# A mixture-of-experts kernel: the first layer's second modulation rows formed in another stage, and the last expert's rows sent by plain transfers awaited in the next stage

## The chip, the cores and the metric

The kernel runs on one core of one Trainium2 chip. The metric is the device time of one execution in microseconds; the time of a kernel is the median of its runs. Everything is float32.

## The reference, cut to what matters

A first block of two layers (l = 0, 1) and then a second block of one layer work on x, 1024 tokens by 1024 features. A layer of the first block, cut to what the change touches:

```python
mod = silu(c) @ w_ada[l] + b_ada[l]                  # six rows of 1024
sh1, sc1, gt1, sh2, sc2, gt2 = split(mod, 6)
h = rms_norm(x, norm1_g[l]) * (1 + sc1) + sh1
o = concat([attention(h), conv_group(h)])            # 4 heads; 31-tap depthwise convolution of 512 channels
x = x + gt1 * (o @ w_out[l])
h = rms_norm(x, norm2_g[l]) * (1 + sc2) + sh2
x = x + gt2 * expert_choice_ffn(h, w_router[l], w_gate[l], w_up[l], w_down[l])
```

In expert_choice_ffn each of 16 experts takes the 128 tokens with the highest affinity for it, computes silu(h @ w_gate) * (h @ w_up) @ w_down for them, weighs the result and adds it to the rows of those tokens. A token may be taken by several experts. The second block reads the x that comes out.

## The kernel before, in words

**Stages.** Each layer of the first block has three stages, and all engines meet at a barrier between two of them: the mixing (mix_one, L618), the output projection with the router (out_projection_one, L1307) and the experts (experts, L1973). Each stage is written out by hand as one instruction list per engine: TensorE (PE), VectorE (DVE), ScalarE (ACT), GpSimd (POOL) and SyncE (SP), which issues the plain DMAs. The engines wait on semaphores. The scope objects `stage` (L125) and `Together` (L134) clear their semaphores and put the barrier when they end.

**Modulation.** The six rows of mod are formed from 1024 by 1024 matrices. A piece is one 128 by 1024 part of such a matrix, 512 KB, eight to a row of mod. SP loads a piece into a slot (`Modulation.load`, L227; from the first reuse of a slot on it waits until the piece before has been added), and VectorE adds it (`Modulation.add`, L240). For the gate rows (2 and 5) it adds up products in an accumulator, which TensorE sums over the partitions (`total`, L261). For the shift and scale rows (0, 1, 3, 4) one SCALAR_TENSOR_TENSOR of 128 by 1024 with the condition's row gives one column of `mods` (L247). `add_bias` (L277) adds b_ada.

**Mixing, first layer.** The mod object of the first layer has 32 pieces: rows 2 and 5 and then 3 and 4 (L4242), four slots in `arena_b`. VectorE's program (L1181 on) has slots to fill beside its own work: `fill(n)` (L1112) gives n instructions, two of three a piece while there are pieces, else a tap of the convolution (`tap`, L1092; SCALAR_TENSOR_TENSOR of 128 by 1024, 124 taps in all). The order is nine early pieces, gate(0), fill(10), gate(1), fill(5), for each of the eight latent tiles three or four more, and later fills that hold taps alone. The 32 attention units follow (L1282): TensorE makes the scores (L885, L889), VectorE takes the maximum (L1286), ScalarE the exponential, VectorE the division by the sum (L1296), TensorE turns the probabilities (L898) and multiplies them with the values (L910). The taps that are left are spread over the units: one in each of the first five, then

```python
some = 1 if u < FIRST_UNITS else left // (N_UNITS - u)      # L1291
```

and six after the last unit (L1299). In the kernel before that makes two a unit and three in the last.

**Output projection.** VectorE starts with the gains of the second norm from row 4 (L1886), describes and normalises the eight channel tiles (L1784 to L1792), then waits for the product of tile 0, multiplies it with gate 1 and adds it to x (`whole_tile`, L1806 and L1802). TensorE's list is fixed (L1583 to L1672): tile 0's product, then m6(0), `constants_row` (L1571, sixteen matmuls in the records of L1575, the router's product with shift row 3), m2(0), the turn of tile 0, m5(0) and so on. GpSimd forms differences of weights and tokens for the block products (L1393, L1389). SP loads four tiles of x and the router, and then stores rows and loads further tiles in order (L1377).

**Experts.** TensorE multiplies, VectorE weighs the result `ye` (L2423), GpSimd gathers each expert's token rows from n_rows by indirect DMA (L2081) and sends `ye` with an indirect DMA that adds in memory to x_rows (L2106), each after the one before has landed. The last expert's result goes as two halves of 512 columns, so that the first leaves while TensorE makes the second (L2429, L2111); `halves` holds their indices. Then GpSimd waits until all have landed (L2113), and the stage ends. The next stage begins with SP's loads of x_rows (L680 in the second layer, L3103 in the second block).

Of the kernel before, what the change touches and what calls it, by code (L numbers as in the profile page):

```python
# [10 lines left out]
F32 = mybir.dt.float32  # L11
# [112 lines left out]
@contextmanager  # L124
def stage(nc, *names):  # L125

    with ExitStack() as held:
        sems = [held.enter_context(nc.semaphore(n)) for n in names]
        yield sems
        nc.clear_and_free_semaphores(sems)  # L130
        nc.all_engine_barrier()
# [486 lines left out]
def mix_one(core, ar, a, l, x_in, entry, w_out_landed, mod, opening):  # L618
# [30 lines left out]
    with ExitStack() as held, stage(  # L649
# [23 lines left out]
        with nc.Block() as block:  # L673
            @block.sync
            def _(sp):
# [3 lines left out]
                else:  # L679
                    load_rows(sp, ar, x_in, entry, range(4))  # L680
# [408 lines left out]
            def _(dve):  # L1089
# [121 lines left out]
                add_bias(core, l, 3, 2).then_inc(biased, 1)  # L1211
# [91 lines left out]
RING = 4  # L1303
TILE_PAIRS = (1, 3, 5)


def out_projection_one(core, together, ar, a, l, w_landed, affT, stored, x_in, x_rows, n_rows_out):  # L1307
# [55 lines left out]
    with nc.Block() as block:  # L1363
        @block.sync
        def _(sp):
            x_t = x_in.rearrange("(t p) d -> p t d", p=P)
            sp.dma_start(x, x_t[:, 0:RING, :]).then_inc(x_first, 16)
            sp.dma_start(routers, a["w_router"][l].rearrange("(k p) e -> p k e", p=P)).then_inc(r_loaded, 16)
            def load_again(t):
# [75 lines left out]
        def _(pe):  # L1445
# [335 lines left out]
        def _(dve):  # L1781
# [85 lines left out]
            def weigh(g):  # L1867
# [18 lines left out]
            nc.vector.scalar_tensor_tensor(core.gain[:], core.mod[:, scale_at:scale_at + KD], 1.0, gains,  # L1886
                                           ALU.add, ALU.mult).then_inc(gained, 1)
            nc.vector.memset(wr[:, :, N_EXP:], 0.0).then_inc(padded, 1)
            dve.wait_ge(gained, 1)
# [83 lines left out]
def experts(core, together, raw, t1, t2, down, landed, mats, affT, stored, idx, gate, n_rows, x_rows, shift_at, next_one, mod, closes):  # L1973
# [21 lines left out]
        "reversed", "chosen")  # L1995
    with ExitStack() as held:
# [14 lines left out]
        xe = [core.h[:, i, :] for i in range(2)]  # L2011
        xeT = [core.h[:, 2 + i, :].rearrange("p (k n) -> p k n", k=KD) for i in range(2)]
# [24 lines left out]
        with nc.Block() as block:  # L2037
# [41 lines left out]
            def _(pool):  # L2079
# [17 lines left out]
                for e in range(N_EXP):  # L2097
# [2254 lines left out]
```

## Time and profile before

| What | Value |
|---|---|
| Median of 3 runs | 3963.72 us (3959.07 to 3964.86) |
| The profiled execution | 3953.93 us, its span 3951.8 us |
| TensorE busy | 3742.7 us, 95% of the span |
| VectorE, ScalarE, GpSimd busy | 2645.4, 918.3, 582.7 us |
| DMA | 682.51 MB, mean 173 GB/s |
| First layer: mixing, output projection, experts | from about 0, 442.2, 576.3 us on |
| Second layer, second block | from 1248.8 and 2484.8 us on |

The busy times are sums over stages with different limits; TensorE's is made of matmuls whose ends are modelled. In the views, L12 is line 12 of the kernel; PE is TensorE's matmuls, PEld its weight loads; an engine's name with a q is its instruction queue, where waits, drains and DMA issues are. A wait is printed behind the instruction that ended it, with the engine that released it.

### The profile page before, as it was taken

Reading aid. Unit: us, or ns where it says so; the run is one execution under the profiler, and the core shown is the slowest. Engines: PE = TensorE matmul, PEld = TensorE weight load, DVE = VectorE, ACT = ScalarE, POOL = GpSimd, SP = SyncE. Lnnn points to the kernel's source line nnn. Section 1 sums busy time; section 2 is a strip of 40 time slices with the busy share of each in tenths; the row PEclk is TensorE's granted clock in tenths of the full one; section 3 lists DMA queues with packets and bytes.
Section 4 is the critical chain, followed back from the end, with each engine's and each line's share of the span. In section 5 each row is a group of like instructions: output and inputs, shape, how many; then the busy total and the mean of one; then the engine's idle time right before and its main releaser. Section 6 shows DMA issues by size and latency. Waiting matters only on the chain. (4 is left out here: it accounts for less than half of the span.)

```text
span 3951.8 us, 41921 instructions
## 1 busy us (share of the span) xinstructions
PE 3742.7 (95%) x16120; PEld 1710.6 (43%) x16120; DVE 2645.4 (67%) x3492; ACT 918.3 (23%) x1769; POOL 582.7 (15%) x497
## 2 busy tenths in 40 slices
PE   8999978999998999996999999899988999999998
PEld 4444433333333444452333333444575444444443
DVE  6988657888885787846888897355443443444676
ACT  3154322111112134422111111333342100000000
POOL 2000212111110000032111110000120022222541
PEclk9999989999999999998999999999999999999999
DMA  8210048999996401026999997311011111111454
GB/s 325 68 43 0 33 157 343 375 381 372 385 360 246 170 0 43 2 95 257 367 371 384 373 379 278 97 38 32 7 45 65 43 43 43 44 52 43 177 207 163
DMA packets 170965, 682.51 MB, mean 173 GB/s; under 512 B 16784, under 2 KB 62480, under 8 KB 121360
## 3 DMA queue, kind: packets, MB, share of 16 engines
q1 hardware_dynamic: 161264, 646.27, 42.8%
q0 software_dynamic: 9504, 33.56, 3.4%
q8 instruction: 130, 2.13, 0.2%
q14 instruction: 67, 0.55, 0.0%
HBM read 637.83 MB, written 41.94 MB: 172 GB/s over the span
## 5 line engine op out<-in xcount | busy, mean ns | idle before, releaser
L2132 PE MATMUL ps<-w_raw,h_act 128*64 128x512 f32 x2048 | 450.9, 592 | 1.3 <-ACT h_act L2250 1.3
L2187 PE MATMUL ps<-w_down,h_act 128*128 128x512 f32 x960 | 417.2, 592 | 0.6 <-DVE h_act L2374 0.6
L2132 PE MATMUL ps<-w_t,h_act 128*64 128x512 f32 x1536 | 342.0, 594 | 0.0
L3875 PE MATMUL ps<-h_act,arena_two 128*128 128x512 f32 x704 | 313.2, 592 | 1.8 <-ACT h_act L514 1.0
L1103 DVE SCALAR_TENSOR_TENSOR y<-y,par_one 128x1024 f32<-128x1024 f32 x240 | 307.3, 1281 | 3.3
L2187 PEld LDWEIGHTS ps<-w_down,h_act 128*128 128x128 f32 x960 | 180.1, 190 | 217.6 <-issue 215.2
L2132 PEld LDWEIGHTS ps<-w_raw,h_act 128*64 128x64 f32 x2048 | 147.5, 137 | 291.4 <-issue 289.9
L704 PE MATMUL ps<-h_act,arena_a 128*128 128x512 f32 x512 | 225.5, 600 | 13.7 <-ACT h_act L940 9.6
L3875 PE MATMUL ps<-arena_two 128*128 128x512 f32 x528 | 237.3, 592 | 0.0
L2717 PE MATMUL ps<-h_act,arena_two 128*128 128x512 f32 x544 | 235.1, 592 | 1.3 <-DVE h_act L525 1.0
L2374 DVE STREAM_TRANSPOSE h_act<-h_act 32x256 f32<-32x256 f32 x480 | 209.3, 436 | 19.6 <-DVE h_act L2365 0.5
L3875 PEld LDWEIGHTS ps<-h_act,arena_two 128*128 128x128 f32 x704 | 133.6, 190 | 170.2 <-issue 169.1
L2132 PEld LDWEIGHTS ps<-w_t,h_act 128*64 128x64 f32 x1536 | 107.9, 137 | 224.7 <-issue 224.7
L2106 POOL DMA_INDIRECT x_rows<-h_act,idx x30 | 101.4, 3379 | 610.3 <-DVE h_act L2423 610.3
L4051 DVE TENSOR_TENSOR gate_row<-gate_row,ps 128x512 f32<-128x512 f32 x110 | 75.4, 686 | 160.9 <-PE ps L3875 159.6
L3976 PE MATMUL ps<-arena_two 128*128 128x512 f32 x362 | 169.2, 592 | 0.0
L3989 ACT ACTIVATE gate_row<-ps 128x512 f32<-128x512 f32 x26 | 15.5, 596 | 638.7 <-PE ps L3875 418.8
L2717 PEld LDWEIGHTS ps<-h_act,arena_two 128*128 128x128 f32 x544 | 103.2, 190 | 130.8 <-issue 128.9
L704 PEld LDWEIGHTS ps<-h_act,arena_a 128*128 128x128 f32 x512 | 97.2, 192 | 137.9 <-issue 118.4
L3875 PEld LDWEIGHTS ps<-arena_two 128*128 128x128 f32 x528 | 100.3, 190 | 126.3 <-issue 126.0
L2342 DVE TENSOR_TENSOR w_raw<-w_raw 128x2048 f32<-128x2048 f32 x64 | 143.5, 2283 | 13.0 <-DMA h_act<-n_rows,idx 13.0
L2348 DVE TENSOR_TENSOR w_t<-w_raw,w_t 128x2048 f32<-128x2048 f32 x64 | 143.4, 2280 | 2.6 <-PE ps L2132 2.6
(534 smaller groups left out, 5740.0 us busy)
## 6 DMA issues: line engine op xcount, KB each, us to landing
w_raw<-in_w_gate SPq DMA_DIRECT2D x128, 1024.0 KB, 7.5
w_raw<-in_w_up SPq DMA_DIRECT2D x128, 1024.0 KB, 10.3
w_down<-in_w_down SPq DMA_DIRECT2D x128, 1024.0 KB, 8.6
arena_two<-in_ffn_w_down SPq DMA_DIRECT2D x44, 1024.0 KB, 4.8
arena_two<-in_ffn_w_up SPq DMA_DIRECT2D x22, 1024.0 KB, 5.0
arena_b<-in_w_ada SPq DMA_DIRECT2D x32, 512.0 KB, 5.4
mod_slot<-in_w_ada_T SPq DMA_DIRECT2D x32, 512.0 KB, 8.2
mod_slot<-in_w_mod_T SPq DMA_DIRECT2D x32, 512.0 KB, 8.7
```

The costliest lines, as they stand in the source:

```text
L704: return nc.tensor.matmul(ps[:, bank + i, :], ar.w_conv[:, n, k, :], h[:, k, i * HALF:(i + 1) * HALF], start=(k == 0), stop=(k == KD - 1))
L1103: nc.vector.scalar_tensor_tensor(acc, src, core.p1("conv_w", t * KC + j), acc, ALU.mult, ALU.add).then_inc(tapped, 1)
L2106: nc.gpsimd.indirect_dma_start(x_rows, bass.IndirectOffsetOnAxis(ap=idx[:, e:e + 1], axis=0), ye, None, compute_op=ALU.add).then_inc(scatt ...
L2132: last = nc.tensor.matmul(out[w * TOK:(w + 1) * TOK, :], left[:, k, :], right[:, w, k, :], start=begins and k == 0, stop=k == KH1 - 1, ski ...
L2187: last = nc.tensor.matmul(ps[:, 4 + i, :], hidT[:, k * P:(k + 1) * P], down[:, c, k % 2, i * HALF:(i + 1) * HALF], start=(k == 0), stop=(k ...
L2342: nc.vector.tensor_tensor(raw[:, w, B12], raw[:, w, B22], raw[:, w, B12], ALU.subtract).then_inc(t3_made, 1)
L2348: nc.vector.tensor_tensor(t2[:, w], raw[:, w, B21], t2[:, w], ALU.subtract).then_inc(t4_made, 1)
L2374: nc.vector.transpose(hidT_k[j * SQUARE:(j + 1) * SQUARE, :, q * SQUARE:(q + 1) * SQUARE], hid_k[q * SQUARE:(q + 1) * SQUARE, :, j * SQUAR ...
L2717: last = nc.tensor.matmul(ps[:, b + i, :], z.ws[:, j % SLOTS, k, :], h[:, k, i * HALF:(i + 1) * HALF], start=(k == 0), stop=(k == KD - 1))
L3875: last = nc.tensor.matmul(ps[:, q % 8, :], left[:, k, :], right[k], start=k == 0, stop=k == KH - 1)
L3976: last = nc.tensor.matmul(ps[:, (7 * n + kind) % 8, :], left, right, start=c == 0, stop=c == n_chunks - 1)
L4051: nc.vector.tensor_tensor(out, left, bank(kind), ALU.add).then_inc(made, 1)
```

## The change

Two parts. First, in layer 0 the pieces of rows 3 and 4 leave the mixing: its mod object keeps 16 pieces, and a second one, `own`, with four slots of its own, is loaded and added in the output projection. SP issues all sixteen loads ahead of its stores. VectorE adds thirteen pieces before tile 0 and three behind it, then the bias and the gains, for which `constants_row` now waits. In layer 1 nothing of this changes.

Second, in both layers the last expert's rows: GpSimd gathers the rows of x that it will write (`had`), VectorE adds them to each half of `ye`, and each half goes out as a plain indirect write. Nobody in the stage waits for these; SP does, at the head of the next stage, on a semaphore `last_landed` that all stages share.

```diff
@@ mix_one, SP (layer 1) and VectorE
                 else:
+                    sp.wait_ge(last_landed, 32 * l)
                     load_rows(sp, ar, x_in, entry, range(4))
...
-                add_bias(core, l, 3, 2).then_inc(biased, 1)
+                if l:
+                    add_bias(core, l, 3, 2).then_inc(biased, 1)
@@ out_projection_one, SP
+            if own is not None:
+                for n in range(own.n_pieces):
+                    own.load(sp, n)
@@ constants_row, TensorE
                 pe.wait_ge(r_loaded, 16)
+                pe.wait_ge(gained, 1)
@@ out_projection_one, VectorE (OWN_FIRST = 13)
+            def scale_gains():
+                nc.vector.scalar_tensor_tensor(core.gain[:], core.mod[:, scale_at:scale_at + KD], 1.0, gains,
+                                               ALU.add, ALU.mult).then_inc(gained, 1)
+                dve.wait_ge(gained, 1)
+            if own is None:
+                scale_gains()
...
+            if own is not None:
+                for n in range(OWN_FIRST):
+                    own.add(dve, n)
             whole_tile(0, plain[0], 1)
+            if own is not None:
+                for n in range(OWN_FIRST, own.n_pieces):
+                    own.add(dve, n)
+                dve.wait_ge(own.added, own.n_pieces)
+                add_bias(core, l, 3, 2).then_inc(own.kept, 1)
+                dve.wait_ge(own.kept, 1)
+                scale_gains()
@@ experts, GpSimd, last expert
+                        nc.gpsimd.indirect_dma_start(had, None, x_rows, bass.IndirectOffsetOnAxis(ap=idx[:, e:e + 1], axis=0),
+                                                     ).then_inc(had_gathered, 16)
                         for i in range(2):
-                            pool.wait_ge(ye_kept, e + i + 1)
+                            pool.wait_ge(summed, i + 1)
                             nc.gpsimd.indirect_dma_start(x_halves, bass.IndirectOffsetOnAxis(ap=halves[:, i:i + 1], axis=0),
-                                                         ye[:, i * HALF:(i + 1) * HALF], None, compute_op=ALU.add).then_inc(scattered, 16)
-                pool.wait_ge(scattered, 16 * (N_EXP + 1))
+                                                         ye[:, i * HALF:(i + 1) * HALF], None).then_inc(last_landed, 16)
@@ experts, VectorE, last expert, each half
+                    dve.wait_ge(had_gathered, 16)
+                    dve.wait_ge(ye_kept, final + i + 1)
+                    nc.vector.tensor_tensor(ye[:, cols], ye[:, cols], had[:, cols], ALU.add).then_inc(summed, 1)
@@ mix_two, SP
+                sp.wait_ge(last_landed, 32 * DEPTH)
                 for t in range(4):
                     rows(t)
@@ block_one
-        second = [(l, 3), (l, 4)] if l == 0 else [(DEPTH, 2), (DEPTH, 5)]
+        second = [] if l == 0 else [(DEPTH, 2), (DEPTH, 5)]
...
+            if l == 0:
+                side = beside.enter_context(nc.sbuf_tensor("mod_side", [P, 2, D], F32, allow_name_mangling=True))
+                own = Modulation(core, a, [(l, 3), (l, 4)], [side[:, 0, :], side[:, 1, :], ar.y[:, KC, 0:D], ar.c[:, KD * D:(KD + 1) * D]], [],
+                                 together.take(*["own_" + n for n in Modulation.names(4)]))
```

## Rows read from the trace of the kernel before

**Rows 1.** Windows, core 0; columns: stretch, its us, busy us (instructions) per engine, clock, DMA

```profile
90.00:140.00 50.00, 50.00 (x147) 25.92 (x146) 45.42 (x77) 14.53 (x68) 0.00 (x0) 1.00 0.53 172
300.00:340.00 40.00, 40.00 (x150) 18.86 (x149) 33.87 (x43) 17.89 (x32) 0.00 (x0) 1.00 0.00 1
482.00:500.00 18.00, 18.00 (x77) 9.40 (x76) 4.32 (x9) 4.68 (x8) 7.41 (x6) 1.00 0.15 58
```

**Rows 2.** Timeline, one attention unit: start, us, engine, line, shapes [idle before]

```profile
365.22 1.23 DVE L1286 TENSOR_REDUCE arena_a<-ps 128x1 f32<-128x1024 f32 x1 [0.64 <-PE ps L889]
```

**Rows 3.** Timeline, first layer: end of mixing, start of output projection

```profile
430.10 10.52 DVE L1103 SCALAR_TENSOR_TENSOR y<-y,par_one 128x1024 f32<-128x1024 f32 x8
...
432.52 7.13 PE L910 MATMUL ps<-arena_a,arena_b 128*128 128x512 f32 x16 [0.74 <-ACT arena_a L1071]
...
439.69 0.60 ACT L1077 ACTIVATE h_act<-ps 128x512 f32<-128x512 f32 x1 [6.74 <-PE ps L910]
...
442.23 0.17 DVE L1886 SCALAR_TENSOR_TENSOR gain<-mod,par_one 128x8 f32<-128x8 f32 x1 [1.61 <-PEq L131]
```

**Rows 4.** Timeline, first layer's output projection around tile 0

```profile
469.50 4.93 POOL L1393 TENSOR_TENSOR arena_b<-arena_c,arena_a 128x512 f32<-128x512 f32 x4 [14.85 <-PE ps L1467]
...
479.36 1.22 DVE L1806 TENSOR_TENSOR arena_a<-ps,gate_row 128x1024 f32<-128x1024 f32 x1 [17.52 <-PE ps L1477]
...
479.60 3.60 PE L1484 MATMUL ps<-arena_b,h_act 128*128 128x512 f32 x8
...
479.84 5.93 POOL L1393 TENSOR_TENSOR arena_b<-arena_c,arena_b 128x512 f32<-128x512 f32 x4 [1.59 <-PE ps L1467]
...
480.70 1.50 DVE L1802 TENSOR_TENSOR arena_a<-arena_a 128x1024 f32<-128x1024 f32 x1
...
483.03 1.85 PE L1575 MATMUL ps<-h_act,mod 128*128 128x16 f32 x16
```

**Rows 5.** Timeline, VectorE, first layer's mixing: a convolution tap and two pieces

```profile
101.51 1.27 DVE L1103 SCALAR_TENSOR_TENSOR y<-y,par_one 128x1024 f32<-128x1024 f32 x1
102.70 1.22 DVE L247 SCALAR_TENSOR_TENSOR arena_b<-arena_b,c_row 128x1024 f32<-128x1024 f32 x1
...
103.84 1.22 DVE L247 SCALAR_TENSOR_TENSOR arena_b<-arena_b,c_row 128x1024 f32<-128x1024 f32 x1
```

**Rows 6.** DMA issues, whole run; KB each, median us from issue to landing

```profile
mod_slot<-in_w_ada_T SPq DMA_DIRECT2D x32, 512.0 KB, 8.2
...
arena_b<-in_w_ada_T SPq DMA_DIRECT2D x16, 512.0 KB, 4.5
...
x_rows<-h_act,idx POOLq DMA_INDIRECT x30, 12.8
...
x_rows<-h_act,idx_halves POOLq DMA_INDIRECT x4, 4.8
```

**Rows 7.** Windows, second layer, around a stretch in which TensorE waits; columns as before

```profile
1486.00:1489.50 3.50, 1.73 (x11) 1.36 (x12) 2.88 (x6) 1.37 (x4) 0.00 (x0) 0.95 0.13 26
1489.50:1493.00 3.50, 3.50 (x19) 2.78 (x17) 0.94 (x2) 1.28 (x2) 0.00 (x0) 0.56 1.01 413
```

**Rows 8.** Timeline, first layer's experts to second layer's mixing

```profile
1211.41 3.35 POOL L2106 DMA_INDIRECT x_rows<-h_act,idx  x1 [35.59 <-DVE h_act L2423]
...
1239.00 0.75 DVE L2429 SCALAR_TENSOR_TENSOR h_act<-ps,gate,gate_row 128x512 f32<-128x512 f32 x1 [6.04 <-PE ps L2206]
1240.02 1.55 POOL L2111 DMA_INDIRECT x_rows<-h_act,idx_halves  x1 [4.77 <-DVE h_act L2429]
1248.77 1.75 SPq L591 DMA_DIRECT2D arena_b<-x_rows  x4
```

**Rows 9.** Line 2037 (the experts' block), both layers: count, ns min/median/max, first and last start

```profile
L2037 POOLq COMPARE_BRANCH  x2: 41/41/41, 1244.8 to 2480.8; - x2
L2037 POOLq DRAIN  x2: 2739/2743/2747, 1244.9 to 2481.0; - x2
```

**Rows 10.** Line 2081, the gathers of token rows, both layers; columns as in rows 9

```profile
L2081 POOL DMA_INDIRECT h_act<-n_rows,idx x32: 936/2112/2463, 606.2 to 2311.8; - x32
```

More of the change, by code:

```diff
@@ L124, in stage @@
 @contextmanager
-def stage(nc, *names):
+def stage(nc, *names, also=()):
     with ExitStack() as held:
@@ L1303, with out_projection_one @@
 RING = 4
+OWN_FIRST = 13
 TILE_PAIRS = (1, 3, 5)
-def out_projection_one(core, together, ar, a, l, w_landed, affT, stored, x_in, x_rows, n_rows_out):
+def out_projection_one(core, together, ar, a, l, w_landed, affT, stored, x_in, x_rows, n_rows_out, own):
     nc = core.nc
@@ L1884, in weigh @@
                                         ALU.mult).then_inc(aff_ready, 1)
-            nc.vector.scalar_tensor_tensor(core.gain[:], core.mod[:, scale_at:scale_at + KD], 1.0, gains,
-                                           ALU.add, ALU.mult).then_inc(gained, 1)
+            def scale_gains():
[4 more added lines that the diff above has]
+                scale_gains()
             nc.vector.memset(wr[:, :, N_EXP:], 0.0).then_inc(padded, 1)
-            dve.wait_ge(gained, 1)
             describe(0)
@@ L1970, in load_down, with experts @@
     eng.dma_start(down[:, c], mats[2][e, c]).then_inc(landed[8 + c], 16)
-def experts(core, together, raw, t1, t2, down, landed, mats, affT, stored, idx, gate, n_rows, x_rows, shift_at, next_one, mod, closes):
+def experts(core, together, raw, t1, t2, down, landed, mats, affT, stored, idx, gate, n_rows, x_rows, shift_at, next_one, mod, closes, last_landed):
     nc = core.nc
@@ L1995, in experts @@
         "reversed", "chosen")
+    had_gathered, summed = together.take("had_gathered", "row_summed")
     with ExitStack() as held:
@@ L2011, in experts @@
         xe = [core.h[:, i, :] for i in range(2)]
+        had = xe[N_EXP % 2]
         xeT = [core.h[:, 2 + i, :].rearrange("p (k n) -> p k n", k=KD) for i in range(2)]
@@ L4219, in program @@
         core = Core(nc, ctx)
+        last_landed = ctx.enter_context(nc.semaphore("last_landed"))
         for l in range(DEPTH):
@@ L4222, in program, with block_one @@
             with Together(nc) as whole, ExitStack() as choice:
-                block_one(core, a, l, a["x"] if l == 0 else x_rows, n_rows, x_rows, choice, whole)
+                block_one(core, a, l, a["x"] if l == 0 else x_rows, n_rows, x_rows, choice, whole, last_landed)
         core.enter(DEPTH)
-        block_two(core, a, x_rows, out)
-def block_one(core, a, l, x_in, n_rows, x_rows, choice, whole):
+        block_two(core, a, x_rows, out, last_landed)
+def block_one(core, a, l, x_in, n_rows, x_rows, choice, whole, last_landed):
     nc = core.nc
@@ L4241, in block_one @@
             opening = Opening(core, a, first, held, ar.y[:, 0, :], ar.y[:, KC, PAD:PAD + S], together.take(*Opening.NAMES))
-        second = [(l, 3), (l, 4)] if l == 0 else [(DEPTH, 2), (DEPTH, 5)]
+        second = [] if l == 0 else [(DEPTH, 2), (DEPTH, 5)]
         mod = Modulation(core, a, [(l, 2), (l, 5)] + second, [ar.x[:, i, :] for i in range(4)], [ar.x[:, 4 + i, :] for i in range(4)],
                          together.take(*Modulation.names(4)))
-        mix_one(core, ar, a, l, x_in, entry, w_out_landed, mod, opening)
-        out_projection_one(core, together, ar, a, l, w_out_landed, affT, stored, x_in, x_rows, n_rows)
+        mix_one(core, ar, a, l, x_in, entry, w_out_landed, mod, opening, last_landed)
+        with ExitStack() as beside:
+            own = None
+            if l == 0:
+                side = beside.enter_context(nc.sbuf_tensor("mod_side", [P, 2, D], F32, allow_name_mangling=True))
+                own = Modulation(core, a, [(l, 3), (l, 4)], [side[:, 0, :], side[:, 1, :], ar.y[:, KC, 0:D], ar.c[:, KD * D:(KD + 1) * D]], [],
+                                 together.take(*["own_" + n for n in Modulation.names(4)]))
+            out_projection_one(core, together, ar, a, l, w_out_landed, affT, stored, x_in, x_rows, n_rows, own)
     mats = [a["w_gate"][l], a["w_up"][l], a["w_down"][l]]
@@ L4259, in block_one, with block_two @@
         next_one = a["par_one"][l + 1] if l + 1 < DEPTH else None
-        experts(core, whole, raw, t1, t2, down, landed, mats, affT, stored, idx, gate, n_rows, x_rows, 3 * KD, next_one, following, l + 1 == DEPTH)
-def block_two(core, a, x_in, out):
+        experts(core, whole, raw, t1, t2, down, landed, mats, affT, stored, idx, gate, n_rows, x_rows, 3 * KD, next_one, following, l + 1 == DEPTH, last_landed)
+def block_two(core, a, x_in, out, last_landed):
     nc = core.nc
@@ L4267, in block_two @@
         z = ArenaTwo(core, held)
-        w_landed = held.enter_context(stage(nc, "wa", "wb"))
-        mix_two(core, z, a, x_in, w_landed)
+        w_landed = held.enter_context(stage(nc, "wa", "wb", also=[last_landed]))
+        mix_two(core, z, a, x_in, w_landed, last_landed)
         second_half(core, z, a, w_landed, x_in, x_in, out)
```

6 lines of the change are left out of this document (3 added, 3 removed).

## The prediction

> **What bounds the kernel now.** I read the windows first. In the first layer's mixing TensorE is busy 50.00 of 50.00 us from 90 to 140 us and 40.00 of 40.00 in the attention loop, while VectorE has a sixth of that loop free [rows 1]. The timeline of one attention unit says the same from VectorE's side: its reduction starts 0.64 us late, waiting for TensorE's score product, in every unit with two taps [rows 2]. So a tap taken out of the loop shortens nothing there. Then the end of the stage: VectorE's eight last taps end at 430.10 + 10.52 = 440.62, TensorE's last products at 432.52 + 7.13 = 439.65 and ScalarE's copy of them at 439.69 + 0.60 = 440.29; the next stage begins at 442.23 [rows 3]. In the output projection VectorE stands still for 17.52 us (461.84 to 479.36) before tile 0, whereas TensorE runs through: it ends tile 0's next block product (m6, line 1609) at 483.03 and goes straight into the sixteen matmuls of the constants row [rows 4], and is busy 18.00 of the 18.00 us from 482 on [rows 1]. Last, the seam between the experts and the next stage, where all engines stand: VectorE's last row half ends at 1239.75, GpSimd issues its scatter at 1240.02, the next stage's first load goes out at 1248.77 [rows 8]. Inside those 9 us GpSimd leaves its landing wait at 1244.8 and then spends 2.75 us in a DRAIN, in both layers alike [rows 9]: the landing wait and the drain come one after the other.
>
> **The change, part by part.** The profiled execution took 3953.93 us (span 3951.8); the median of the three runs is 9.79 us above it. I make the sum against 3953.93 and put that difference back on at the end.
>
> *Sixteen pieces out of the mixing.* The fill slots stay, so sixteen taps move up into them, into the stretch from 97 to 140 us, and sixteen taps fewer stand in the attention loop. A tap holds VectorE 1.19 us to the next start, a piece 1.14 [rows 5]: 16 x 0.05 = 0.8 us more, beside a TensorE that is saturated in that stretch [rows 1]; I cost it at nothing, and at 0.8 us if that cover were gone. The attention loop gains nothing while TensorE sets its pace. By line 1291 the last unit then carries two taps and not three, so VectorE's tail has seven taps: 10.52 x 7/8 = 9.2 us, ended at 439.3. ScalarE's copy is late next, at 440.29. Gain 440.62 - 440.29 = **0.3 us**. SP issues sixteen loads less here, which nothing waits for.
>
> *Thirteen pieces into VectorE's pause.* 13 x 1.14 = 14.8 us fit into 17.52 with 2.7 to spare [rows 4, 5], if the data are there. Four slots hold pieces 0 to 3, loaded from the start of the stage, some 15 us ahead. Each later load waits for the addition that frees its slot. The same 512 KB loads landed in 4.5 us in the mixing, and in 8.2 us beside the experts' weights [rows 6]; here only the rows of x are beside them, all early, so I take 4.5 and keep 8.2 as upper end. One round of a slot is then 4.5 + 1.14 = 5.64 us, piece 12 begins at 461.84 + 3 x 5.64 = 478.8 and ends at 479.9, and tile 0 is late by 0.5 us. On SP the first store of x stands behind all sixteen loads; the last of them goes out at piece 11's end, before that store is due, and costs nothing.
>
> *Three pieces, the bias and the gains in front of the constants row.* Tile 0's two instructions take 479.36 to 482.20 [rows 4], shifted by 0.5 to 482.7. Three pieces are 3.4 us. Two of them lie beside GpSimd's fourth difference, which took 5.93 us where VectorE was at work and 4.93 where it was not, while VectorE's addition beside it took 1.50 [rows 4]; I add 0.5 us for both. The bias and the gains are two instructions of at most 16 columns, 0.17 us each by the gains' row of before [rows 3], with a wait behind each, 0.4 us. TensorE may begin the constants row at 482.7 + 3.4 + 0.5 + 0.4 = 487.0 instead of 483.03: **a stall of 4.0 us**. Behind the new wait on its queue stand m2(0), the turn of tile 0 and everything else of the stage; it is dense, so the stall passes on whole. Bounds: without collision and with timely data tile 0 ends at 482.2 and the stall is 482.2 + 3.4 + 0.3 - 483.0 = 2.9 us; with 8.2 us a load, piece 12 ends at 461.84 + 3 x 9.34 + 1.14 = 491.0 and the stall is about 15.
>
> The Trainium skill (GPSIMD Engine Reference, 1 Specifications) speaks against this place: GpSimd shares its SBUF interfaces with VectorE and contends with VectorE instructions that have two SBUF inputs, as a piece has. The trace agrees in kind, with the 5.93 against 4.93 us. By the rule taken whole, the two engines taking turns, the 2.3 us of pieces beside the fourth difference would cost 2.3 us and not 0.5, and the sum below would be +1.6 and not -0.2.
>
> *TensorE's clock after the stall.* In the second layer TensorE was busy 1.73 us of 3.50, at waits, and the stretch behind it ran at a granted 0.56, that is mostly at 1.2 GHz and not 2.4 [rows 7]. The new stall leaves TensorE less busy than that, so I expect one stretch like that of rows 7 at half clock; of some 3.4 us it loses half, **1.7 us**. None and two are the bounds, 0 and 3.4.
>
> *The last expert's rows, twice.* New on GpSimd: a gather of x's rows behind the scatter of expert 14. That scatter is issued at 1211.41 [rows 8] and lands 12.8 us later [rows 6], at 1224.2; with an issue of 0.94 to 2.46 us [rows 10] and the 4.8 us in which a half scatter lands, the rows are there by 1231.5, before either half is due, at 1232.7 and 1239.75. The last down product hides it; without that cover it would cost up to these 7 us. New on VectorE: one addition of 512 columns behind each half, 0.75 us as its neighbour [rows 8]; only the second is on the path. The sum for the first seam: 1239.75 + 0.75 + 0.27 (VectorE to GpSimd, as 1239.75 to 1240.02) = 1240.8 issue of the second half. The issue of an accumulating half is 1.55 us [rows 8]; a plain gather of whole rows took from 0.94 us when undisturbed [rows 10]; between the two I take 1.25 and get 1242.0. Now no landing wait; 0.1 us to the DRAIN, 2.75 us in it [rows 9], and from its end to the next stage's first load 1248.77 - 1247.65 = 1.1 us: 1246.0 instead of 1248.77. The landing, 4.8 us after the issue [rows 6], falls at 1245.6, 0.4 us before SP asks for it. **Gain 2.8 us a seam, 5.6 for two.** That takes the drain as a fixed time of its own. Bounds for a seam: if it is no part of the path any more, the landing decides and the load goes out at 1245.6, gain 3.2; if the drain cannot end before the transfers have landed and needs its 2.75 us behind that, 1245.6 + 0.1 + 2.75 + 1.1 = 1249.5, a loss of 0.8.
>
> **Sum:** 4.0 + 1.7 - 0.3 - 5.6 = -0.2 us; 3953.7 for an execution like the profiled one, 3963.5 for the median. About 0.2%, 7.9 us, is what a measurement of this kernel can tell from no change.
>
> **Rivals.**
> (a) *The change does not do what it says: the code awaits the transfers later, but the drain waits for them where it was.* For it: it took 2.75 us on a GpSimd whose transfers had landed and whose last instruction had ended 3 us before [rows 8, 9], so it does something tied to them. Against it: both drains are equal to 8 ns, like a fixed time. It turns the 5.6 us of gain into 1.6 of loss: 4.0 + 1.7 - 0.3 + 1.6 = +7.0, 3970.7.
> (b) *Slower: the four slots starve.* Place: VectorE's additions from piece 4 on, in front of tile 0. Each us that a load takes beyond 4.5 moves tile 0 by 3 us, so from a landing of 7.2 us on the whole is over 7.9 us slower; at 8.2 us it is 3.7 x 3 - 0.2 = +10.9, 3974.6. For it: the same loads did take 8.2 us elsewhere [rows 6]. Against it: that was beside the experts' weights. Together with (a) a landing of 4.8 us is enough.
> (c) *Faster: the attention loop follows its taps.* 16 x 1.28 us are out of it; were VectorE its bound, the time would be 20.5 us less, 3943. Against it: TensorE's 40.00 of 40.00 and VectorE's wait in each unit [rows 1, 2].
> (d) *The stall stays small:* loads in time, no collision, and the clock granted in full behind it: 2.9 - 0.3 - 5.6 = -3.0, 3960.7. For it: sixteen matmuls of 16 columns come first behind the stall, and they lose little at half clock. Against it: rows 4 and 7.
>
> **How the numbers follow.** Chances: forecast 0.48, (a) 0.22, (b) 0.11, (c) 0.06, (d) 0.13. The forecast and (d) lie within 0.2%; so does about half of (a), whose 7.0 us is just under the bound and goes over it with a landing a little longer; (b) is slower, (c) faster, and I move some for the scatter of a median of three runs, 3 us to either side. Faster 0.09, same 0.70, slower 0.21. The range: downward the forecast with both seams at their best and the stall at its least, 2.9 - 0.3 - 6.4 = -3.8, with the scatter 3956; upward (a) with 1 us more of landing, +10, 3974.
>
> **What would show it.** Right: the taps end before 440; VectorE's pause before tile 0 is nearly gone, thirteen pieces in it at 1.14 us with short waits for loads at every fourth; TensorE idle 3 to 5 us in front of the constants row, released by VectorE's gains; a granted clock under 1 just behind; unit times in attention unchanged; the GpSimd DRAIN beginning at the end of the last issue and 2.7 us long; seams of 6.3 us and not 9. Wrong: attention units shorter than before with one tap; the drain reaching past the landing; the stall over 6 us with loads as releaser; SP waiting on the last rows well after the barrier.

## The result and the profile after

The changed kernel takes 3974.62 us (median of 10 runs, 3970.29 to 3976.69), the kernel before 3964.92 us in 10 runs beside it. The ratio is 1.0025 (95% interval 1.0018 to 1.0033): 9.7 us slower, where the sum of the forecast was -0.2 us.

**Which part of the difference of the two profiles counts.** The spans differ by 23.1 us (3974.9 and 3951.8), the medians by 9.7. Three stretches whose instructions the change leaves alone, or nearly so, hold 13 us of it: the mixing up to the last turn of channels (+2.1), the second layer between the seams (+3.7) and the second block (+7.0, from 1467.0 to 1474.0 us). The second block is the same list of instructions in all kernels of this study, and in their fourteen profiled executions it took 1465.1 to 1480.0 us; the granted clock of the executions lay between 0.976 and 0.981. In these fourteen the longer second blocks go, on the whole, with the lower clocks. The profiled execution before was a lucky one, and only stretches are compared from here on, each by its own two ends.

**The output projection.** I measure it from the last turn of channels (back, L1474) to the turn of tile 0 (L1544). The kernel before, timeline of TensorE, around [rows 4]:

```profile
479.16 0.60 PE L1467 MATMUL ps<-con,arena_b 128*128 128x128 f32 x4
...
488.25 1.04 PE L1537 MATMUL ps<-con,arena_a 128*128 128x128 f32 x8
```

That is 9.09 us. The same view after, with VectorE and GpSimd between:

```profile
463.86 1.22 DVE L247 SCALAR_TENSOR_TENSOR mod_side<-mod_side,c_row 128x1024 f32<-128x1024 f32 x1
...
470.90 1.23 DVE L247 SCALAR_TENSOR_TENSOR mod_side<-mod_side,c_row 128x1024 f32<-128x1024 f32 x1 [1.04 <-DMA mod_side<-in_w_ada_T]
...
471.60 8.28 POOL L1400 TENSOR_TENSOR arena_b<-arena_c,arena_a 128x512 f32<-128x512 f32 x4 [14.77 <-PE ps L1474]
...
472.25 2.08 DVE L247 SCALAR_TENSOR_TENSOR y<-y,c_row 128x1024 f32<-128x1024 f32 x1
...
479.84 2.17 POOL L1419 TENSOR_TENSOR h_act<-h_act,y 128x512 f32<-128x512 f32 x1
...
481.26 0.60 PE L1474 MATMUL ps<-con,arena_b 128*128 128x128 f32 x4
...
482.08 2.12 POOL L1396 TENSOR_TENSOR h_act<-h_act 128x512 f32<-128x512 f32 x1
...
484.26 5.40 PE L1491 MATMUL ps<-arena_b,h_act 128*128 128x512 f32 x8 [2.40 <-POOL h_act L1396]
...
487.34 1.22 DVE L1814 TENSOR_TENSOR arena_a<-ps,gate_row 128x1024 f32<-128x1024 f32 x1
...
488.67 2.17 DVE L1810 TENSOR_TENSOR arena_a<-arena_a 128x1024 f32<-128x1024 f32 x1
...
490.76 2.28 DVE L247 SCALAR_TENSOR_TENSOR mod_side<-mod_side,c_row 128x1024 f32<-128x1024 f32 x1
...
495.19 1.21 DVE L247 SCALAR_TENSOR_TENSOR arena_c<-arena_c,c_row 128x1024 f32<-128x1024 f32 x1
...
496.65 0.17 DVE L1895 SCALAR_TENSOR_TENSOR gain<-mod,par_one 128x8 f32<-128x8 f32 x1
...
496.96 3.57 PE L1583 MATMUL ps<-h_act,mod 128*128 128x16 f32 x16 [7.30 <-DVE gain L1895]
...
500.37 5.90 PE L1491 MATMUL ps<-arena_c,y 128*128 128x512 f32 x8
...
506.10 1.04 PE L1544 MATMUL ps<-con,arena_a 128*128 128x128 f32 x8
```

Here it is 506.10 - 481.26 = 24.84 us, **15.75 more**. The thirteen pieces do fill the pause of [rows 4], but only six run at the 1.14 us of [rows 5]. From 472 us on, beside GpSimd's second difference (t2 in the kernel, the row at 471.60), each takes 2.1 to 2.3, and GpSimd's four instructions take 8.28 us where they took 4.93 [rows 4], its sums 2.17 and 2.12 where 1.2 to 1.3. So TensorE waits twice. The first wait, 2.40 us for GpSimd's sum s2, was not in the prediction at all. The second, 7.30 us, is the forecast one, for VectorE's gains, and nearly twice as long as the 4.0 us forecast for all waiting. The constants row then takes 3.57 us and m2(0) 5.90 where they took 1.85 [rows 4] and 3.68; from the constants row to the turn of tile 0 it is 9.14 us and was 5.22. The multiply of tile 0 (L1814) takes its usual 1.22 us in the middle of all this: one of its operands is in PSUM. The windows (stretch, its us, busy us and instructions of PE, PEld, DVE, ACT, POOL, clock, DMA share, GB/s) have the clock, 1.00 in [rows 1] from 482 on:

```profile
482.00:495.00 13.00, 5.40 (x8) 2.03 (x8) 12.89 (x11) 3.89 (x6) 11.95 (x7) 0.85 0.52 164
495.00:505.00 10.00, 8.04 (x22) 5.49 (x23) 2.95 (x10) 0.00 (x0) 0.00 (x0) 0.51 0.13 52
```

**The end of the mixing.** After the change ScalarE's copy ends last (442.81), and VectorE's seven taps before it (441.83), where before it was VectorE's eight [rows 3]. From the copy's end to SP's first load of the next stage it is 1.53 us; before it was 1.89, to the load at 442.18:

```profile
442.18 0.37 SPq L1367 DMA_DIRECT2D arena_a<-in_x  x1
```

That is 0.36 us less, for 0.3 in the forecast. The timeline after, around the end of the stage:

```profile
432.62 9.21 DVE L1104 SCALAR_TENSOR_TENSOR y<-y,par_one 128x1024 f32<-128x1024 f32 x7
...
442.21 0.60 ACT L1078 ACTIVATE h_act<-ps 128x512 f32<-128x512 f32 x1 [6.73 <-PE ps L911]
...
444.34 0.37 SPq L1370 DMA_DIRECT2D arena_a<-in_x  x1
```

**The seams.** VectorE's weighing of the last half ends at 1256.97 + 0.75 = 1257.72. From there to SP's first load at 1264.03 it is 6.31 us; before it was 1248.77 - 1239.75 = 9.02 [rows 8]. In the second layer 6.32 and not 9.27. The timeline after, GpSimd, VectorE and SP at the first seam:

```profile
1237.67 1.00 POOL L2133 DMA_INDIRECT h_act<-x_rows,idx  x1 [4.92 <-DMA x_rows<-h_act,idx]
...
1256.97 0.75 DVE L2454 SCALAR_TENSOR_TENSOR h_act<-ps,gate,gate_row 128x512 f32<-128x512 f32 x1 [5.24 <-PE ps L2231]
...
1257.82 0.69 DVE L2458 TENSOR_TENSOR h_act<-h_act 128x512 f32<-128x512 f32 x1
...
1258.79 0.96 POOL L2137 DMA_INDIRECT x_rows<-h_act,idx_halves  x1 [5.80 <-DVE h_act L2458]
...
1264.03 1.75 SPq L591 DMA_DIRECT2D arena_b<-x_rows  x4
```

Line 2061, the experts' block, answers to [rows 9] (count, ns min/median/max, first and last start): GpSimd's DRAIN is longer, but it begins 0.2 us before the row of the last issue, and ends (1258.6 + 4.37 = 1263.0) 3.2 us behind the issue's end at 1259.75. The gather of x's rows, issued at 1237.67, landed some 5.1 us later (the median), before the first half was due, as forecast.

```profile
L2061 POOLq DRAIN  x2: 4372/4376/4380, 1258.6 to 2495.4; - x2
```

So 15.75 - 2.71 - 2.95 = +10.1 us, against the measured 9.7.

### The profile page after: what moved, and what is told of

Same layout as the page of the kernel before. It is cut to its first block and busy times, and to the rows that moved or that the text cites. A ratio compares the mean times of both kernels' runs of the same rounds, so it can differ in the third digit from the quotient of the medians.

```text
span 3974.9 us, 41926 instructions
## 1 busy us (share of the span) xinstructions
PE 3761.3 (95%) x16120; PEld 1720.5 (43%) x16120; DVE 2659.6 (67%) x3496; ACT 919.6 (23%) x1769; POOL 589.7 (15%) x499
## 3 DMA queue, kind: packets, MB, share of 16 engines
q8 instruction: 130, 2.13, 0.2%
## 5 line engine op out<-in xcount | busy, mean ns | idle before, releaser
L705 PE MATMUL ps<-h_act,arena_a 128*128 128x512 f32 x512 | 226.5, 602 | 13.5 <-ACT h_act L941 9.3
## 6 DMA issues: line engine op xcount, KB each, us to landing
w_raw<-in_w_up SPq DMA_DIRECT2D x128, 1024.0 KB, 10.1
```

Of the source, the lines that this page charges most:

```text
L705: return nc.tensor.matmul(ps[:, bank + i, :], ar.w_conv[:, n, k, :], h[:, k, i * HALF:(i + 1) * HALF], start=(k == 0), stop=(k == KD - 1))
```

## Theories

**T:** the loss is all in the output projection. VectorE instructions with two operands in SBUF and GpSimd's take turns, so that both slow down; what is then late passes on through GpSimd's sum and VectorE's gains to TensorE, and TensorE's clock falls behind the waits. **N:** sixteen pieces and their loads are too much for that pause, whoever works beside them. **G:** the seams' gain is given back in the next stage. **C:** the clock's fall costs nothing in the end. Each kernel ran beside the kernel before. Below, "the stretch" is that from the last turn of channels to the turn of tile 0. For every kernel of this study the difference of its stretch and its two seams to before lies inside the interval of its measured total; the traces are what tells near variants apart.

## Experiments: the two parts alone

**seam_only** leaves the rows in the mixing (no `own`, and `constants_row` does not wait for the gains):

```diff
-        second = [] if l == 0 else [(DEPTH, 2), (DEPTH, 5)]
+        second = [(l, 3), (l, 4)] if l == 0 else [(DEPTH, 2), (DEPTH, 5)]
```

> Only the second part of the change (last expert's rows plain, awaited in the next stage); rows 3 and 4 are added in the mixing as before. Theory T (the loss lies wholly in the first layer's output projection, each seam gives back 2.7 to 2.9 us): 5.7 us less than before, ratio 0.9986. Rival G (the seams' gain is given back in the next stage, whose first loads start earlier but compete with the tail of the transfers): no difference. Rival M (the change disturbs something else, such as the granted clock in the mixing): more than before.

Measured: 3958.98 us, ratio 0.9988 (0.9979 to 0.9997), or 4.8 us less (1.2 to 8.3). The stretch to the turn of tile 0 is 9.09 us again, the seams are 6.32 and 6.31 us.

**rows_only** has the last expert of the kernel before (accumulating halves, awaited in the stage) and the rows in the output projection.

> Only the first part (rows 3 and 4 in the output projection), the last expert as before. Theory T: 15.4 us more than before (9.7 + 5.7), ratio 1.0039; in the profile TensorE idle 2.4 us before the first block product m6 and 7.3 us before the constants row, and half clock for some 13 us around them. Rival G: 9.7 us more, as the whole change, since the seams would be worth nothing.

Measured: 3981.65 us, ratio 1.0046 (1.0034 to 1.0059), or 18.2 more (13.5 to 23.4). The stretch is 25.39 us, +16.3, with waits of 2.80 and 7.31 us. G falls: the seams' gain is real, and the rows cost more than the whole change does.

## Experiments: what the rows cost

**psum_row** lets the pieces of `own` take their second operand from PSUM, where ScalarE has put half of the condition's row (cut; rows 3 and 4, and with them the router's choice, come out otherwise, the list of instructions of the stretch stays):

```diff
-            nc.vector.scalar_tensor_tensor(self.slots[s], self.slots[s], 1.0, self.core.c_row[:], ALU.mult, ALU.mult,
+            half = self.core.ps[:, 2, :].unsqueeze(1).to_broadcast([P, NH, HALF])
+            slot = self.slots[s].rearrange("p (i n) -> p i n", i=NH)
+            nc.vector.scalar_tensor_tensor(slot, slot, 1.0, half, ALU.mult, ALU.mult,
                                            accum_out=self.core.mods[:, b, at:at + 1]).then_inc(self.added, 1)
```

> The whole change, but the sixteen pieces multiply with a half row of the condition held in PSUM (read twice) instead of the full row in SBUF; length of the instructions, their number, the loads and all waits stay. Rows 3 and 4 get other values by this. Theory T (two SBUF operands on VectorE and GpSimd at work slow each other to about half): pieces 1.14 us apart beside GpSimd's differences as well, GpSimd's four differences 4.9 us and not 8.3, tile 0 at about 482, no wait of TensorE for GpSimd's sum, a stall before the constants row of about 3 to 4 us, and the whole within 2 us of before. Rival N (sixteen additions and their loads are simply too much for that pause): pieces late all the same, 9.7 us more than before.

Measured: ratio 1.0005 (0.9996 to 1.0013). In the timeline no piece is long any more, and GpSimd's four differences take 4.96 us:

```profile
470.37 1.22 DVE L251 SCALAR_TENSOR_TENSOR mod_side<-mod_side,ps 128x1024 f32<-128x1024 f32 x1 [1.18 <-DMA mod_side<-in_w_ada_T]
...
470.97 4.96 POOL L1407 TENSOR_TENSOR arena_b<-arena_c,arena_a 128x512 f32<-128x512 f32 x4 [15.71 <-PE ps L1481]
...
478.98 1.22 DVE L251 SCALAR_TENSOR_TENSOR y<-y,ps 128x1024 f32<-128x1024 f32 x1 [1.34 <-DMA y<-in_w_ada_T]
...
482.87 1.22 DVE L1823 TENSOR_TENSOR arena_a<-ps,gate_row 128x1024 f32<-128x1024 f32 x1
...
490.10 3.56 PE L1590 MATMUL ps<-h_act,mod 128*128 128x16 f32 x16 [5.43 <-DVE gain L1904]
...
493.50 6.17 PE L1498 MATMUL ps<-arena_c,y 128*128 128x512 f32 x8
```

The stretch is 18.89 us, +9.8, so taking the contention away gives back 6.0 of the 15.75. But the pieces now stand at landings, 3.7 us in all (the loads of pieces 4 to 12 land in 3.5 to 6.0 us, 5.1 on average, where 4.5 was taken), tile 0 begins at 482.87, 2.0 us late by its distance from the last turn (2.24 and not 0.20 us), and the stall is 5.43 and not the 3 to 4 that I had expected.

**psum_slots** adds the second layer's two gate rows, unused till then, as fifth and sixth slot:

```diff
-                own = Modulation(core, a, [(l, 3), (l, 4)], [side[:, 0, :], side[:, 1, :], ar.y[:, KC, 0:D], ar.c[:, KD * D:(KD + 1) * D]], [],
+                own = Modulation(core, a, [(l, 3), (l, 4)], [side[:, 0, :], side[:, 1, :], ar.y[:, KC, 0:D], ar.c[:, KD * D:(KD + 1) * D], core.gates1[:, 1, :], core.gates2[:, 1, :]], [],
```

> As psum_row (no contention), with six slots for the pieces and not four. There the additions stood 3.7 us at landings and tile 0 came 2.0 us late. Theory L (each load waits for its slot, a round of load and addition): with six slots these waits are gone, tile 0 comes within 0.3 us of its time, the stall before the constants row is 3.5 to 3.8 us and not 5.4, and the whole is 2 us less than psum_row. Rival (a load takes longer the more are under way): the waits stay.

Measured: ratio 0.9998 (0.9989 to 1.0007). No piece waits for a landing, and VectorE itself waits 2.13 us for tile 0's product, as the forecast had it. So N falls for the thirteen: with six slots and nobody in the way they fit. Its timeline:

```profile
476.21 1.22 DVE L251 SCALAR_TENSOR_TENSOR mod_side<-mod_side,ps 128x1024 f32<-128x1024 f32 x1
...
479.56 1.23 DVE L1823 TENSOR_TENSOR arena_a<-ps,gate_row 128x1024 f32<-128x1024 f32 x1 [2.13 <-PE ps L1491]
...
486.38 3.56 PE L1590 MATMUL ps<-h_act,mod 128*128 128x16 f32 x16 [2.98 <-DVE gain L1904]
```

The wait is 2.98 us, shorter than the 3.5 to 3.8 expected, the stretch 15.38 us, +6.3, or 3.5 less than in psum_row where 2 were expected. What is left is 3.15 us of waiting and 3.15 of clock (3.56 and 5.12 us against 1.85 and 3.68).

**warm** fills TensorE's waits of the changed kernel with matmuls that nobody reads:

```diff
+                    nc.tensor.matmul(ps[:, 2, :], channels(0, 0), ws[:, 0, first_half], start=True, stop=True)
```

> The whole change, with 5 matmuls of 512 columns whose result nobody reads put in front of the first block product m6 and 18 in front of the constants row, to fill TensorE's two waits of 2.4 and 7.3 us (5 x 0.43 = 2.1 and 18 x 0.43 = 7.7 us, the latter ending near the release). Theory T: VectorE's end at the gains stays where it is, TensorE keeps its clock, m6 takes 3.6 and not 5.4 us, the constants row 1.85 and not 3.57, m2(0) 3.7 and not 5.9: 5.7 us less than the change, 4.0 more than before. Rival C (the clock falls anyway, or its fall is covered by other engines): 9.7 us more than before, as the change.

Measured: ratio 1.0030 (1.0020 to 1.0040). A miss of mine: one such matmul is two records of 0.43 us, so 18 took 15.6 us (the constants row of [rows 4] says as much: sixteen records for its eight matmuls), and the constants row began at 502.08, 8 us after the gains. The constants row, m6 and m2(0) then took 1.85, 3.60 and 3.68 us. The clock's share is hidden under the overrun.

> As warm, whose 23 matmuls took 20.1 us and so overran the waits by 8.3 us (a float32 matmul of 512 columns takes 0.86 us, not the 0.43 that was reckoned): now 3 in front of m6 (2.6 us for a wait of 2.4) and 8 in front of the constants row (6.9 us for 7.3). Theory T: clock 1.00 from 475 to 510 us, m6 3.6, constants row 1.85, m2(0) 3.7 us; 5.2 to 5.7 us less than the change, that is 4 to 4.5 more than before. Rival C (the clock's fall costs nothing in the end): 9.7 more than before.

Measured (**warm_fit**, 3 and 8 matmuls): ratio 1.0020 (1.0011 to 1.0029), no less than the change within the intervals. TensorE still stood idle for 2.16 us in front of the constants row, which took 2.76 us and m2(0) 6.21: the granted clock was 0.50 from 496.3 to 503.0 us all the same. The stretch is 24.45 us, 0.4 less than in the change. So the experiment missed its purpose a second time. Once more, with ten in place of eight:

> As warm_fit, which left TensorE idle for 2.2 us ahead of the constants row and had a half clock from there on (constants row 2.8, m2(0) 6.2 us): now 10 matmuls there (8.6 us for 9.1). Theory T, with the clock's cost read as the constants row and m2(0) alone, since m6's slow run lies inside the wait for VectorE: constants row 1.85, m2(0) 3.7 us; from the last turn of channels to the turn of tile 0 it takes 20.3 us and not 24.2, the whole 3.9 us less than the change, 6 more than before. Rival C: no difference to the change.

(These 20.3 and 24.2 us, like the 8.5 us expected for half_early, count from the end of the last turn; the stretches in the text count from its start, 0.6 us more.)

The timeline of TensorE in warm_full, the ten matmuls (20 records) and the constants row:

```profile
488.27 8.75 PE L1619 MATMUL ps<-arena_c,h_act 128*128 128x512 f32 x20
...
497.45 1.93 PE L1583 MATMUL ps<-h_act,mod 128*128 128x16 f32 x16 [0.43 <-DVE gain L1903]
...
499.23 3.68 PE L1491 MATMUL ps<-arena_c,y 128*128 128x512 f32 x8
```

Measured (**warm_full**): ratio 1.0018 (1.0009 to 1.0027). The wait is 0.43 us, the constants row takes 1.93, the granted clock is 1.00 throughout, and the stretch is 21.18 us, 3.7 less than in the change. C falls by the trace; by the total, 7.1 us more than before (3.6 to 10.7) where the trace gives 6.4, it cannot be told from the change. m6, slow or not, ends within the wait for VectorE; only the constants row and m2(0) pay for the clock.

**psum_warm** is psum_row with six such matmuls in front of the constants row:

> As psum_row (second operand from PSUM; rows 3 and 4 get other values), with 6 matmuls nobody reads in the remaining wait before the constants row. It measured 3.1 us more than before without them. Theory T: the three causes add up, so with contention and clock both gone 5.4 us of waiting are left against 5.7 from the seams: the same as before within 1.5 us, 3.5 to 4.2 less than psum_row. Rival: clock and contention overlap, and nothing more is gained, +3.1.

Measured: ratio 0.9995 (0.9986 to 1.0004). The stretch is 14.77 us, +5.7, 4.1 less than in psum_row. Waiting and clock add up. Its timeline of TensorE:

```profile
490.83 1.93 PE L1590 MATMUL ps<-h_act,mod 128*128 128x16 f32 x16 [0.28 <-DVE gain L1908]
...
492.61 3.68 PE L1498 MATMUL ps<-arena_c,y 128*128 128x512 f32 x8
```

**half_rows** moves row 4 alone and puts its eight pieces before tile 0:

```diff
-        second = [] if l == 0 else [(DEPTH, 2), (DEPTH, 5)]
+        second = [(l, 3)] if l == 0 else [(DEPTH, 2), (DEPTH, 5)]
...
-                own = Modulation(core, a, [(l, 3), (l, 4)], [side[:, 0, :], side[:, 1, :], ar.y[:, KC, 0:D], ar.c[:, KD * D:(KD + 1) * D]], [],
+                own = Modulation(core, a, [(l, 4)], [side[:, 0, :], side[:, 1, :], ar.y[:, KC, 0:D], ar.c[:, KD * D:(KD + 1) * D]], [],
...
-OWN_FIRST = 13
+OWN_FIRST = 8
```

> The whole change with half the dose: row 3 stays in the mixing, row 4 alone is formed in the output projection, its eight pieces all before tile 0. Theory T: six of them end before GpSimd's second difference begins, two lie beside it and take 2.2 us each, GpSimd is late by at most 3 us out of the slack that it has before the last products of tile 0, the pause has room for all, and TensorE does not wait: 5.7 us less than before, as seam_only. Rival P (each piece in that pause costs its share): half of 15.4 back, 2 us more than before.

Measured: ratio 0.9990 (0.9981 to 0.9999). The stretch is 12.42 us, +3.3, and not the +0 expected. The pieces cost TensorE nothing (tile 0 starts 0.20 us behind the last turn, as before, and VectorE waits 4.5 us for it), but the bias and the gains stand behind tile 0, beside GpSimd's fourth difference (t4, from 481.29 on), and two instructions of 16 and 8 columns hold VectorE as long as a large one (timeline of half_rows):

```profile
481.29 5.92 POOL L1400 TENSOR_TENSOR arena_b<-arena_c,arena_b 128x512 f32<-128x512 f32 x4
...
482.33 1.25 DVE L281 TENSOR_TENSOR mod<-mod,par_one 128x16 f32<-128x16 f32 x1
...
483.62 1.17 DVE L1895 SCALAR_TENSOR_TENSOR gain<-mod,par_one 128x8 f32<-128x8 f32 x1
...
484.94 1.93 PE L1583 MATMUL ps<-h_act,mod 128*128 128x16 f32 x16 [1.18 <-DVE gain L1895]
...
486.71 5.38 PE L1491 MATMUL ps<-arena_c,y 128*128 128x512 f32 x8
```

**half_early** therefore puts the bias and the gains before tile 0 (cut):

```diff
+                scale_gains()
             whole_tile(0, plain[0], 1)
```

> As half_rows (row 4's eight pieces alone in the pause), with the bias and the gains before tile 0 and not behind it. There the two instructions of 16 and 8 columns stood beside GpSimd's fourth difference and held VectorE 1.3 us each, TensorE waited 1.2 us for them and lost 1.7 us of clock behind. Theory T (any VectorE instruction with two SBUF operands waits for GpSimd, however short): TensorE does not wait any more, the turn of tile 0 comes 8.5 us after the last turn of channels as in the kernel before, and the whole is as fast as seam_only, 5.7 us less than before. Rival: the pieces themselves cost something, and it stays at 2 to 4 less than before.

Measured: 3956.30 us, ratio 0.9983 (0.9974 to 0.9992), the fastest kernel here. The stretch is 9.09 us, as before. The two short instructions are as slow (1.11 and 1.19 us), in a place where nobody waits, as its timeline shows:

```profile
474.81 1.11 DVE L281 TENSOR_TENSOR mod<-mod,par_one 128x16 f32<-128x16 f32 x1
...
475.95 1.19 DVE L1895 SCALAR_TENSOR_TENSOR gain<-mod,par_one 128x8 f32<-128x8 f32 x1
...
483.31 1.85 PE L1583 MATMUL ps<-h_act,mod 128*128 128x16 f32 x16
```

The trace has TensorE's constants row begin without a wait. The kernel is faster than before and after; against seam_only (0.9988) the intervals overlap, so nothing shows that moving row 4 brings a gain of its own.

## Experiments: what the seams gain

**seam_wait** is seam_only with GpSimd waiting for the plain transfers in the stage; **seam_acc** is seam_only with accumulating halves, awaited in the next stage.

```diff
@@ seam_wait: GpSimd, behind the last issue
+                pool.wait_ge(last_landed, 32 * (2 if closes else 1))
@@ seam_acc: GpSimd, last expert; the gather of x's rows and VectorE's addition are gone
-                                                         ye[:, i * HALF:(i + 1) * HALF], None).then_inc(last_landed, 16)
+                                                         ye[:, i * HALF:(i + 1) * HALF], None, compute_op=ALU.add).then_inc(last_landed, 16)
```

> As seam_only, but GpSimd awaits the plain transfers at the end of the stage, as before, ahead of the DRAIN. They land 2.7 us after their issue. If the DRAIN is a fixed time of its own (forecast): 1.7 us more wait a seam, DRAIN still 2.7 to 3.2 us, 3.4 us more than seam_only for two seams, seam of 8 us. If the DRAIN waits for the transfers itself (rival a): it gets shorter by that, and the seam stays 6.3 us, no difference to seam_only.

> Only the seams, and of these only the waiting is moved: the last expert's two halves stay accumulating transfers (no gather of x's rows, no addition on VectorE), SP awaits them in the next stage. From the rows of before and of seam_only: the issue takes 1.55 us and the DRAIN some 3 us behind it, in place of an issue of 0.96 us behind an addition of 0.8 us: 0.2 us shorter to the DRAIN's end, a seam of about 6.1 to 6.3 us, unless the landing (4.8 us after the issue, 0.3 us after the VectorE instruction) comes later than that: 0.27 + 4.8 = 5.1 us, it does not. Theory F (the DRAIN is a fixed time, the gain comes from not waiting, and making the transfers plain brings nothing beyond that): as seam_only. Rival (the plain form is what pays): no better than before.

Measured: seam_wait 0.9990 (0.9981 to 0.9999), seam_acc 0.9991 (0.9982 to 1.0000); totals can't separate them from seam_only, the traces can. First seam, from the end of the weighing to SP's load, in us:

| | awaited in the stage | awaited in the next |
|---|---|---|
| accumulating halves | 9.02 (before) | 7.52 (seam_acc) |
| plain halves | 7.90 (seam_wait) | 6.32 (seam_only) |

The timeline of seam_wait at the first seam, and the DRAIN by line (count, ns min/median/max, first and last start):

```profile
1240.52 0.75 DVE L2453 SCALAR_TENSOR_TENSOR h_act<-ps,gate,gate_row 128x512 f32<-128x512 f32 x1 [5.24 <-PE ps L2230]
...
1242.34 0.96 POOL L2135 DMA_INDIRECT x_rows<-h_act,idx_halves  x1 [5.80 <-DVE h_act L2457]
...
1249.17 1.75 SPq L591 DMA_DIRECT2D arena_b<-x_rows  x4
```

```profile
L2059 POOLq DRAIN  x2: 2821/2824/2828, 1245.2 to 2481.3; - x2
```

The same two views of seam_acc:

```profile
1240.16 0.75 DVE L2450 SCALAR_TENSOR_TENSOR h_act<-ps,gate,gate_row 128x512 f32<-128x512 f32 x1 [6.04 <-PE ps L2227]
...
1241.19 1.55 POOL L2133 DMA_INDIRECT x_rows<-h_act,idx_halves  x1 [4.77 <-DVE h_act L2450]
...
1248.43 1.75 SPq L591 DMA_DIRECT2D arena_b<-x_rows  x4
```

```profile
L2059 POOLq DRAIN  x2: 6373/6466/6560, 1241.0 to 2476.4; - x2
```

In the second seam it is 9.27, 7.70, 7.9 and 6.32 us. A half lands 4.8 us after its issue if it accumulates [rows 6] and 2.7 us if it is plain. With everything landed the DRAIN takes 2.74 to 2.82 us. With a transfer under way its end follows the landing: in seam_acc 1241.19 + 4.8 = 1246.0 and 1241.0 + 6.4 = 1247.4, in the changed kernel 1258.79 + 2.7 = 1261.5 and 1263.0. With each transfer's own landing in place of the median, all 22 such DRAINs of the eleven kernels that do not await the halves in the stage end 1.39 to 1.44 us behind it, the accumulating ones too. So neither reading of mine holds alone. The DRAIN is not a fixed time (seam_acc was expected at 6.1 to 6.3 us and took 7.5), and it does not add its whole time to the landing either. Moving the wait is worth 1.5 us and the plain form another 1.2, which is the landing 2.1 us sooner less VectorE's addition; what the DRAIN does in its 1.4 us is not shown.

## Why the prediction was wrong

Where -0.2 us was forecast, the traces give 15.75 - 5.66 = +10.1, and +9.7 with the 0.4 of the mixing's end. Term by term:

| Term | Forecast | Measured | From |
|---|---|---|---|
| Mixing end | -0.3 | -0.4 | change |
| Stall: three pieces, bias and gains behind tile 0 | 3.0 | 3.15 | psum_slots |
| Stall: loads that come late | 0.5 | 2.45 | psum_row less psum_slots |
| Stall: contention | 0.5 | 6.2 | change less psum_row |
| Clock behind the stall | 1.7 | 3.9 | change |
| Two seams | -5.6 | -5.66 | change |

(The split goes in the order in which the runs took the causes away, contention first; in the change itself the pieces stood only 1.04 us at landings. The stalls are taken as constants row less last turn, less the 3.87 us of before: 7.02, 9.47 and 15.70 us. The clock is the constants row to the turn of tile 0, 9.14 us against 5.22.)

- **The step that failed** is "Thirteen pieces into VectorE's pause", with the three behind it. It counted 13 x 1.14 = 14.8 us, though [rows 4] show GpSimd at its second difference from 469.50 on and its sums behind, half of the pause. I saw the collision only for the pieces behind tile 0, and priced it from a pair that collides for a part of its time (5.93 against 4.93 us): VectorE's first instruction there reads PSUM. Seven of the thirteen pieces took 2.1 to 2.3 us, one instruction of each engine in turn (alone they start 1.14 and 1.23 us apart), and tile 0 began 6.08 us behind the last turn, not the 0.7 that was forecast.
- The Trainium skill (GPSIMD Engine Reference, 1 Specifications) names the contention, as the prediction had cited. Here the "rule taken whole" was right: the two pieces beside the fourth difference took 2.28 and 2.27 us. But I applied it to 2.3 us of pieces and not to the pause, and its +1.6 fell short with the rest. The Trainium skill (SBUF — State Buffer, Who interferes with whom) adds that a VectorE instruction with at most one SBUF input, outside the 2-port modes, does not contend, and calls the shared ports an exclusive lock. psum_row agrees with the first (1.22 us a piece beside GpSimd), half_rows with the second (1.25 us for 16 columns).
- **GpSimd's side was not costed.** Its sum s2 was taken to be in time; it came late by 2.4 us. In the change this lies inside the longer wait for the gains, and costs nothing more.
- **Rival (b)**, the slots starve, was a part of it, at a landing well under its 7.2 us: with four slots the pieces stood 3.7 us at landings, once nothing slowed them. Under contention they stood 1.04 us: each piece takes longer, and the loads have more time.
- **The clock:** one stretch at half clock was allowed for, and the constants row and m2(0) paid 1.7 and 2.2 us. 3.4, the upper bound, was exceeded a little. Rival (d) had said that the small matmuls of the constants row lose little at half clock; they took 3.57 us for 1.85.
- **The seams** came out at 5.66 for 5.6, by luck, by two errors that cancel: the landing was taken as 4.8 us (2.7), and the DRAIN as independent of it. With a landing at 4.8 the seam would have been 8.4 us by an estimate from these rows (6.3 + 2.1), a gain of 0.6 and not 2.7. The sign set down for this, the drain reaching past the landing, is in the trace. Rival (a) was right in its mechanism and wrong in its size: the DRAIN does wait for the landing, but ends 1.4 us behind it and not 2.75, so its +1.6 does not happen. (One reading was off without consequence: the first half was due at 1232.96, not 1232.7.)
- **The cover** of the mixing held: eight traces with pieces moved have the last turn of channels at 478.46 to 481.57 us, four without them at 479.16 to 481.66.
- The range ended at 3974, and 3974.6 lies just outside, because the stall was 11.8 us for 4.0; the chance of 0.21 for slower was too small, as contention in the pause stood in no rival.

## What to carry to other kernels

An idle engine is not a free slot: before work goes into VectorE's pause, look at which instructions GpSimd has in that stretch, and count one VectorE instruction with two SBUF operands and one of GpSimd as taking turns, short ones included. Operands in PSUM, or a place where GpSimd stands, avoid it; with eight pieces and their gains ahead of tile 0 the same idea cost nothing. When TensorE's release hangs on that work, add the clock of what comes next, and count an experiment's filler in the trace's records.

## What the runs showed of the hardware

- A VectorE instruction of 16 columns took 1.25 us beside GpSimd's differences, 0.17 us elsewhere.
- The GpSimd DRAIN at the end of a block took 2.74 to 2.82 us with all transfers landed, and ended 1.39 to 1.44 us after the landing with one under way.
- An indirect half row transfer was issued in 0.96 us and landed in 2.7 plain, in 1.55 and 4.8 accumulating.
- Behind a wait of 2.16 us (warm_fit) the granted clock was 0.50 from 496.3 to 503.0 us, and the constants row and m2(0) took 2.76 and 6.21 us for 1.85 and 3.68. Behind a wait of 1.18 us (half_rows) the constants row still took 1.93, but the clock was 0.50 from 487.2 to 490.5 and m2(0) took 5.38. Behind waits of 0.28 and 0.43 us (psum_warm, warm_full) it was 1.00 throughout. Half clock is the lower of the two levels, 1.2 GHz.
